# Three seven-product fours in each gate/up chunk, two of them with weight sums made by adding DMAs

### What is the reference?

```python
D_MODEL, D_FF, SEQ = 2048, 5632, 256

def swiglu(x, w_gate, w_up, w_down):
    return (jax.nn.silu(x @ w_gate) * (x @ w_up)) @ w_down

def second_block(x, ...):
    for i in range(DEPTH):          # DEPTH is 1
        x = x + 0.5 * swiglu(rmsnorm(x, ffn1_norm[i]), ffn1_w_gate[i], ffn1_w_up[i], ffn1_w_down[i])
        x = x + hybrid_mixer(rmsnorm(x, mix_norm[i]), ...)
        x = x + 0.5 * swiglu(rmsnorm(x, ffn2_norm[i]), ffn2_w_gate[i], ffn2_w_up[i], ffn2_w_down[i])
    return rmsnorm(x, final_norm)
```

### What does the change do?

The chunk order of the feed-forwards is now their own, with three fours in 22 groups in place of two in 20. The second four's outer sums are still made by VectorE. Those of the first ("early") and the third ("late") are made by GpSimd's DMAs: two write weight blocks into a buffer, and once these have landed, two more add weight blocks in place. The late sums use h_turned, and so follow the chunk's exchange in GpSimd's queue; the early ones of the next chunk follow behind. VectorE, where it made the outer sums, now waits for them to have landed. The four_right load of such a four brings one tile in place of two. A third set of combined activations is made ahead of the loop, and the loop on each engine runs over two chunks in five turns.

```diff
 CHUNK_ORDER = ([("left", k) for k in range(2, 7)] + four(0) + [("left", 7), ("right", 2)] + four(1)
                + [("right", k) for k in range(3, G_D)])
 CHUNK_GROUPS = len(CHUNK_ORDER)
-SUMS_PER_CHUNK = FOURS + 4 + 1
 LAST_FOUR = max(o for o, (kind, _) in enumerate(CHUNK_ORDER) if kind == "inner")
 TURNED_AT = len(CHUNK_ORDER) - 4
 LEFT_DONE = max(o for o, (kind, _) in enumerate(CHUNK_ORDER) if kind in ("left", "inner"))
+
+
+FFN_FOURS = 3
+SUM_KINDS = ("outer", "early", "late", "inner")
+
+
+def landed_four(k, outer):
+    return [(outer if part == "outer" else part, k) for part in FOUR_PARTS]
+
+
+FFN_ORDER = ([("left", k) for k in range(3, 7)] + landed_four(0, "early") + [("left", 7)] + four(1) + [("right", 3)]
+             + landed_four(2, "late") + [("right", k) for k in range(4, G_D)])
+FFN_CHUNK = len(FFN_ORDER)
+FFN_LAST_FOUR = max(o for o, (kind, _) in enumerate(FFN_ORDER) if kind == "inner")
+FFN_TURNED_AT = FFN_CHUNK - 3
+FFN_TURN = 2
+FFN_TURNS = (FF_CHUNKS - 1) // FFN_TURN
...
         h_turned, h_back = top, top + QUADS * TURN * 4
         h_turned, _ = place_at("h_turned", [P, CHUNK], F32, h_turned)
         h_back, _ = place_at("h_back", [P, CHUNK], F32, h_back)
-        four_hi, four_lo = (h[:, KF - 4 * FOURS // TILES:KF, :].rearrange("p k n -> p (k n)").rearrange(
-            "p (q i n) -> p q i n", q=FOURS, i=4) for h in (h_hi, h_lo))
+        four_hi, four_lo = (h[:, KF - 4 * FFN_FOURS // TILES:KF, :].rearrange("p k n -> p (k n)").rearrange(
+            "p (q i n) -> p q i n", q=FFN_FOURS, i=4) for h in (h_hi, h_lo))
+        early_tile = KF - 4 * FFN_FOURS // TILES - W // SEQ
+        early_all, _ = place_at("early_all", [P, KF * SEQ // W + 1, W], F32, region + early_tile * SEQ * 4)
+        early_sums = early_all[:, 0:KF * SEQ // W + 1:KF * SEQ // W, :]
         down_hi, down_lo = (a[:, KD - 2 * DOWN_FOURS:KD, :].rearrange("p k n -> p (k n)").rearrange(
             "p (q i n) -> p q i n", q=DOWN_FOURS, i=4) for a in (act_hi, act_lo))
         down_raw = h_sb[:].rearrange("p h n -> p (h n)").rearrange("p (q i n) -> p q i n", q=TILES, i=4)
         down_x = g_sb[:].rearrange("p h n -> p (h n)").rearrange("p (k n) -> p k n", n=SEQ)
         gfinal, top = place_at("gfinal", [P, D], F32, top)
         four_raw = h_turned[:].rearrange("p (q i n) -> p q i n", q=FOURS, i=4)
+        late_sums = h_turned[:].rearrange("p (t n) -> p t n", n=W)
         four_x = h_sb[:].rearrange("p h n -> p (h n)").rearrange("p (k n) -> p k n", n=SEQ)
 
 
...
 
                     before = place_of_load(n - RING, at.n["group"])
                     sp.wait_ge(lo_ready, at.target("group", before + 1 - at.n["group"]))
-                rows = w[k * TILES * P:(k + 1) * TILES * P, :].rearrange("(t p) n -> p t n", p=P)
+                half_place = kind_of(at.n["group"]) == "four_right" and kind_of(at.n["group"] + 1) in ("early", "late")
+                tiles = slice(1, 2) if half_place else slice(0, TILES)
+                rows = w[k * TILES * P:(k + 1) * TILES * P, :].rearrange("(t p) n -> p t n", p=P)[:, tiles, :]
                 main = width - (HEADS if extra is not None else 0)
                 cols = slice(col, col + main) if isinstance(col, int) else bass.ds(col, main)
-                sp.dma_start(raw[:, slot, :, 0:main], rows[:, :, cols]).then_inc(raw_in[slot], 16)
+                sp.dma_start(raw[:, slot, tiles, 0:main], rows[:, :, cols]).then_inc(raw_in[slot], 16)
                 if extra is not None:
                     sp.dma_start(raw[:, slot, :, main:width],
                                  rows[:, :, extra:extra + HEADS]).then_inc(raw_in[slot], 16)
...
                     pool.dma_start(back[quad * QUAD:(quad + 1) * QUAD].rearrange("p (a r) -> p a r", a=QUADS),
                                    blocks[n % 2][quad][:, :, 0:run]).then_inc(turn_landed, 16)
 
+            def landed_sums(dest, landed, w_gate, w_up, k, chunk, use):
+
+                cols = slice(chunk * W, (chunk + 1) * W)
+                even, odd = slice(2 * k * P, (2 * k + 1) * P), slice((2 * k + 1) * P, (2 * k + 2) * P)
+                pool.dma_start(dest[:, 0, :], w_gate[even, cols]).then_inc(landed, 16)
+                pool.dma_start(dest[:, 1, :], w_up[even, cols]).then_inc(landed, 16)
+                pool.wait_ge(landed, 64 * use + 32)
+                pool.dma_start(dest[:, 0, :], w_up[even, cols], accum_op=ALU.add).then_inc(landed, 16)
+                pool.dma_start(dest[:, 1, :], w_up[odd, cols], accum_op=ALU.add).then_inc(landed, 16)
+
+            def ffn(at_group, exchange_at, w_gate, w_up, use):
+
+                first, third = (next(k for kind, k in FFN_ORDER if kind == outer) for outer in ("early", "late"))
+                early_at = next(o for o, (kind, _) in enumerate(FFN_ORDER) if kind == "early")
+                pool.wait_ge(group_used, at_group + G_D)
+                landed_sums(early_sums, early_in, w_gate, w_up, first, 1, use)
+                for i in range(FF_CHUNKS):
+                    exchange(exchange_at + i, h_turned[:], h_back[:])
+                    if i + 1 < FF_CHUNKS:
+                        landed_sums(late_sums, late_in, w_gate, w_up, third, i + 1, use + i)
+                    if i + 2 < FF_CHUNKS:
+                        pool.wait_ge(lo_ready, at_group + 2 * G_D + i * FFN_CHUNK + early_at + 1)
+                        landed_sums(early_sums, early_in, w_gate, w_up, first, i + 2, use + i + 1)
+
             for i in range(5):
                 exchange(EX_MLA + i, mla_turned[i], mla_back[i])
             for i in range(4):
...
                 for j in groups(G_D, act_hi, act_lo):
                     pass
                 pe.wait_ge(four_ready, FOUR_READY["ffn1" if first_one else "ffn2"])
-                for i in at.loop(pe, FF_CHUNKS - 1, dict(group=CHUNK_GROUPS, unit=2, chunk=1, paired=1)):
-                    for j in paired(CHUNK_ORDER, act_hi, act_lo, four_hi, four_lo):
-                        if j == 3:
-                            h_turns()
+                for i in at.loop(pe, FFN_TURNS, dict(group=FFN_TURN * FFN_CHUNK, unit=2 * FFN_TURN, chunk=FFN_TURN,
+                                                     paired=FFN_TURN)):
+                    for turn in range(FFN_TURN):
+                        for j in paired(FFN_ORDER, act_hi, act_lo, four_hi, four_lo):
+                            if j == 3:
+                                h_turns()
                 for c in (0, 2):
                     for j in paired(DOWN_ORDERS[c // 2], h_hi, h_lo, down_hi, down_lo,
                                     ends_by_half=4 if not first_one and c else 0):
...
                     return
                 width = LAT2 if LAT2_FIRST <= m < LAT2_END else W
                 slot = m % RING
-                if kind_of(m) in ("outer", "inner"):
+                if kind_of(m) == "early":
+                    at.n["early"] += 1
+                    act.wait_ge(early_in, at.target("early", 0, 64))
+                    source = early_sums
+                elif kind_of(m) == "late":
+                    at.n["late"] += 1
+                    act.wait_ge(late_in, at.target("late", 0, 64))
+                    source = late_sums
+                elif kind_of(m) in ("outer", "inner"):
                     at.n["made"] += 1
                     act.wait_ge(sums_made, at.target("made"))
                     source = sums_at(m)[kind_of(m) == "inner"]
...
                 raw_filled(m)
                 raw_filled(m + 1)
                 dve.wait_ge(lo_ready, at.target("group", m - 1 - at.n["group"]))
+                if kind_of(m + 2) == "early":
+                    at.n["early"] += 1
+                    dve.wait_ge(early_in, at.target("early", 0, 64))
+                    return
+                if kind_of(m + 2) == "late":
+                    at.n["late"] += 1
+                    dve.wait_ge(late_in, at.target("late", 0, 64))
+                    return
                 nc.vector.tensor_tensor(sums_at(m)[0], raw_blocks[:, outer_tiles(m)[0], :],
                                         raw[:, load_index(m + 1) % RING, 0, :].unsqueeze(1).to_broadcast([P, TILES, W]),
                                         ALU.add).then_inc(sums_made, 1)
...
                     dve.wait_ge(turned, at.target("turn", 1))
                 dve.wait_ge(sums_made, at.target("made"))
                 outer, inner = sums_at(m)
-                sum_settled(nc.vector.tensor_tensor(inner[:, 0, :], outer[:, outer_tiles(m)[1], :],
+                t1 = outer_tiles(m)[1] if kind_of(m + 2) == "outer" else 0
+                sum_settled(nc.vector.tensor_tensor(inner[:, 0, :], outer[:, t1, :],
                                                     raw[:, load_index(m + 1) % RING, 1, :], ALU.add))
                 nc.vector.tensor_tensor(inner[:, 1, :], inner[:, 0, :], raw[:, load_index(m) % RING, 1, :],
                                         ALU.add).then_inc(sums_made, 1)
```

(91 more changed lines are left out.)

### What did one profiled run look like?

The page is one execution under the profiler, slowest core; times in us unless marked ns, Lnnn a source line. Parts: engine busy times, 40 slices in busy tenths (PEclk is TensorE's granted clock), DMA queues, the critical chain, the costliest instruction groups (busy, mean ns, idle before and its releaser), DMA issues.

```text
span 2562.7 us, 33112 instructions
## 1 busy us (share of the span) xinstructions
PE 2546.0 (99%) x11441; PEld 2111.1 (82%) x11441; DVE 1985.3 (77%) x2363; ACT 1341.0 (52%) x1563; POOL 203.2 (8%) x345
## 2 busy tenths in 40 slices
PE   9999999999999999999999999999999999999998
PEld 8888888888888888787878888888888888888887
DVE  7766675888888887787886667776678888888877
ACT  5554553555555555455554554555455555555544
POOL 0122110000000000001100410000100000000000
PEclk9999999999999999999999999999999999999999
DMA  7888786577776766768776677666767777776655
GB/s 218 249 263 234 220 238 193 178 223 228 222 228 221 227 208 205 222 202 256 243 228 207 188 230 214 213 213 206 241 197 223 223 228 222 229 218 233 205 189 180
DMA packets 280071, 561.55 MB, mean 219 GB/s; under 512 B 22827, under 2 KB 25785, under 8 KB 279721
## 3 DMA queue, kind: packets, MB, share of 16 engines
q1 hardware_dynamic: 257120, 489.61, 61.0%
q0 software_dynamic: 22208, 70.19, 9.1%
q10 hardware_dynamic: 648, 0.52, 0.1%
HBM read 526.02 MB, written 34.22 MB: 219 GB/s over the span
## 4 chain that ended last, share of the span: by engine, by line
PE 87%; DVE 6%; DMA 4%; issue 2%; ACT 1%; POOL 0%; SPq 0%; DVEq 0%; ACTq 0%; POOLq 0%
PE acc L734 30%; PE acc L847 16%; PE acc L850 16%; PE acc L854 16%; DVE wlo L1838 3%; DMA raw<-in_w_in 2%; PE tr L854 1%; PE tr L850 1%; PE tr L847 1%; DMA raw<-in_ffn_w_down 1%; PE s_ps L979 1%; PE o_ps L1003 1%; PE o_ps L854 1%; PE s_ps L847 1%; PE s_ps L854 1%
## 5 line engine op out<-in xcount | busy, mean ns | idle before, releaser
L1303 ACT ACTIVATE whi<-raw 128x1024 fp32r<-128x1024 f32 (+1 forms) x929 | 935.3, 1020 | 689.3 <-PE acc L854 293.9
L1838 DVE TENSOR_TENSOR wlo<-raw,whi 128x1024 fp32r<-128x1024 f32 (+1 forms) x929 | 1068.1, 1174 | 278.8 <-ACT whi L1303 264.0
L847 PE MATMUL acc<-whi,act_hi 128*128 128x512 f32 x1426 | 397.1, 389 | 1.7 <-DVE qkv_lo L1908 1.7
L854 PE MATMUL acc<-wlo,act_hi 128*128 128x512 f32 x1426 | 397.1, 389 | 0.2 <-DVE wlo L1838 0.2
L850 PE MATMUL acc<-whi,act_lo 128*128 128x512 f32 x1426 | 397.0, 389 | 0.0
L847 PEld LDWEIGHTS acc<-whi,act_hi 128*128 128x128 f32 x1426 | 267.6, 188 | 57.6 <-ACT whi L1303 2.1
L854 PEld LDWEIGHTS acc<-wlo,act_hi 128*128 128x128 f32 x1426 | 267.6, 188 | 56.1 <-DVE wlo L1838 0.6
L850 PEld LDWEIGHTS acc<-whi,act_lo 128*128 128x128 f32 x1426 | 267.7, 188 | 55.5
L734 PE MATMUL acc<-whi,act_hi 128*128 128x512 f32 (+1 forms) x832 | 228.9, 396 | 0.6 <-DVEq L1980 0.4
L734 PE MATMUL acc<-whi,act_lo 128*128 128x512 f32 (+1 forms) x832 | 221.5, 387 | 0.0
L734 PE MATMUL acc<-wlo,act_hi 128*128 128x512 f32 (+1 forms) x832 | 221.3, 387 | 0.0
(11 more groups left out here) (441 smaller groups left out, 2830.8 us busy)
## 6 DMA issues: line engine op xcount, KB each, us to landing
raw<-in_w_in SPq DMA_DIRECT2D x280, 512.0 KB, 4.6
raw<-in_ffn_w_gate SPq DMA_DIRECT2D x176, 512.0 KB, 4.6
raw<-in_ffn_w_up SPq DMA_DIRECT2D x176, 512.0 KB, 4.2
raw<-in_ffn_w_down SPq DMA_DIRECT2D x176, 512.0 KB, 4.6
raw<-in_w_out SPq DMA_DIRECT2D x64, 512.0 KB, 4.7
turn_dram<-h_turned POOLq DMA_DIRECT2D x25, 512.0 KB, 3.2
h_back<-turn_dram POOLq DMA_DIRECT2D x100, 128.0 KB, 4.6
raw<-in_w_sg_out SPq DMA_DIRECT2D x24, 512.0 KB, 4.3
```

The costliest lines, as they stand in the source:

```text
L847: nc.tensor.matmul(bank, left_hi, whi[:, slot, t, :], start=fresh, stop=False, skip_group_check=True)
L854: last = nc.tensor.matmul(bank, left_hi, wlo[:, slot, t, :], start=False, stop=uses[str(bank)] == o and t == TILES - 1, skip_group_check=True)
L1303: nc.scalar.activation(whi[:, slot, tiles, 0:width], source[:, tiles, 0:width], ACT.Copy).then_inc(hi_ready, 1)
L1838: nc.vector.tensor_tensor(wlo[:, slot, tiles, 0:width], split_source(m)[:, tiles, 0:width], whi[:, slot, tiles, 0:width].bitcast(F32), ALU ...
```

### How long did it take before?

| | |
|---|---|
| time, median of 3 runs | 2568.68 us (2564.56 to 2572.69) |
| the profiled execution's own time | 2564.46 us |
| its span in the profile | 2562.7 us |
| TensorE busy | 2546.0 us, 99% of the span |
| VectorE busy | 1985.3 us, 77% |
| ScalarE busy | 1341.0 us, 52% |
| GpSimd busy | 203.2 us, 8% |
| DMA | 561.55 MB, 219 GB/s over the span |

### Did it help?

The edit cost 3.9% of the run time.

The kernel with the change took 2670.37 us (median of 8 runs, 2665.52 to 2678.83) against 2571.72 us for the kernel before in the same comparison (8 runs): a ratio of 1.039, 95% interval 1.037 to 1.041. The profiled execution took 2675.0 us, with a span of 2672.9 us. The loss lies in the chunk loops of the two feed-forwards. The exchange issues from the close of chunk 0 to that of chunk 9 go from 507.64 to 937.03 us in the first (before, 507.74 to 887.11) and from 1967.54 to 2393.77 in the second (before, 1905.11 to 2285.91): 50.0 and 45.4 us more, 95 of the 110 us between the two spans. A chunk of the first takes 47.7 us, where the period before was 42.15 us and the forecast was 41.5.

What follows compares the result with a forecast made beforehand. TensorE was taken to bound the kernel: 0.68 us saved in each of 20 chunks, 13.6 us in all, gives 2555 us, and 3 us lost to fuller DMA queues makes 2558 us, range 2553 to 2594.

Steps and rivals of the forecast that it cites:

- the forecast: Feed-forward chunk loops: a chunk takes 41.5 us with the third four, where the period before was 42.15 us.
- What bounds the kernel: Gate/up chunk: TensorE bounds it, busy all 42.00 us; a third four saves 0.68 us in each of 20 chunks.
- VectorE's load: Each feed-forward chunk: VectorE gets about 2.0 us more work, 38.1 of 41.5 us, which still fits with thin slack.
- When the late sums land: Chunk opening about 587.5: late sums land near 609 us; anything after about 610.5 stalls TensorE.
- What lateness costs: Each chunk: sums landing near 613 us, past about 610.5, lose 2.3 us against 0.68 gained.
- The rival named beforehand: Late sums: adding transfers take twice 4.6 us or delay weight loads as much, about 2600 us; chance of slower 0.31.
- Fuller DMA queues: DMA queues, 0.71 busy, get some 1.5 MB more per chunk on 8.4: about 0.15 us a chunk, 3 us lost.

### Why was the prediction wrong?

The main cause of the slowdown: VectorE waited in each chunk for the late sums to land (the weight sums of the third four, which GpSimd's DMAs make by two writes and two adding transfers, behind the exchange that carries h_turned through DRAM to h_back), and TensorE starved behind it. VectorE waited 99.9 us for them in all. With these transfers left at the same place in the queue and of the same size, but made a chunk earlier into buffers of their own, the kernel took 2575.59 us in place of 2670.37, 1.0025 of the kernel before (1.0007 to 1.0043).

**What bounds the kernel.** The prediction had TensorE bound a chunk, and a third four (21 products in place of 24) save 0.68 us of it. Both were right. When the third four's sums were made a chunk earlier and spread out in time (2569.68 us), nine chunks of the first feed-forward took 41.6 us each, against 41.5 forecast; those of the second took 42.2, and 41.7 without the first of them.

**VectorE's load.** Forecast as 38.1 us a chunk; 37.7 us was measured. It fitted, but it was not free: after the wait VectorE was behind, and began the chunk's close (its work on the results at the chunk's end) 2.1 us after TensorE's end, where before it was 0.2. With the third four's sums made by VectorE itself (38.7 us a chunk, 2576.42 us in all), a chunk took 42.3 us, no better than before.

**When the late sums land: the step that failed.** The prediction put them at 17 us after the exchange's issue and 21.5 us after the chunk's opening, with some 1.5 us to spare. Measured in one chunk were 20.3 and 26.5 us. Of the 17 us, the 5.7 until GpSimd is through the exchange were right. What was mis-sized is the landing of each of the two pairs, taken from the median of the h_back transfers, 4.6 us: with the issue of the pair it made 5.7 us, and the writes took 7.6 us until the adding pair was issued, the adding pair 7.0 us until it had landed. The first write landed in 6.1 us and stood behind the exchange's own return in the same queue; issued ahead of it, it took 4.1 us and the kernel 2631.5 us. With plain writes in place of the adding pair, the second pair landed after 5.7 us, and the kernel took 2594.1 us. The Trainium skill, on its page "DMA: Bandwidth & Descriptors" in "Rules for kernel authors", says that an accumulating DMA reads its destination and writes it later. The runs fit that in one point: 5120 more packets on the software queue for the same bytes (40128 against 35008); what these packets carry, no run shows. Last, the exchange itself was issued 6.2 us after the chunk's opening, not 4.5, since VectorE closed the chunk late.

**What lateness costs.** The rival named beforehand was this very one, adding transfers that take too long, but at 2600 us. It counted a microsecond lost for each one late. In the run the chunk's time is the length of a ring: the late sums start when the last chunk closes, and the chunk closes a fixed time after they land, so no slack elsewhere takes anything up. Added up from the trace, with the landing as measured and all else as before, that ring is 42.7 us (20.3 to the landing, 1.4 until TensorE goes on, 16.5 of products, 0.2 and 4.3 for the close), only 1.2 more than the 41.5 forecast. VectorE's late close is in the ring too, with 1.9 us more, and so is the clock, with another 1.9: after 2.8 us without work the granted clock of the next stretch was 0.61, and products came 0.43 us apart in place of 0.23. That makes the 46.5 us of this chunk. Over the run TensorE was idle 97 us and not 17, and busy 30 us longer with fewer products. The Trainium skill, on its page "TensorE: Matmul & The Clock Gate" in Part 1, has the clock follow how busy the engine has lately been. The trace agrees in that this drop followed a wait, but in a chunk shortly after (699 to 746 us) a wait of 3.5 us was followed by no drop, and that chunk still took 46.98 us, with TensorE idle for 4.7 us of it.

**Fuller DMA queues.** Forecast as a loss of 3 us in all, from some 1.5 MB more on 8.4 MB a chunk (225 GB/s over 42.00 us, the rate before, make 9.5 MB). With the sums made a chunk earlier at the same place in the queue the kernel was 8 us over the one before, and not 13.6 under it, so some 22 us do go elsewhere. Of these, the last chunk of each feed-forward, which still waited for its late sums, accounts for about 4.7 us each (46.2 us against 41.5). In the profiled execution (5 us above the median) most of the rest lies in the second feed-forward: nine chunks of the first took 374 us against 379.4 before, but those of the second 387 against 380.8. The first of those nine alone took 48.5 us, and VectorE waited in it 3.3 and 2.7 us for loads of up weights. Why these loads came late there was not tested.

### What carries over to other kernels?

A transfer that starts when a stage closes and is needed within the next stage is part of a ring whose length is the stage's time: add up the ring from the trace, with each transfer's landing as it will be in that queue at that moment, and not with the median of other transfers. If it comes near the stage's time, give the data a buffer of its own and make it a stage earlier; here that took back 94 of 100 us with the same bytes. Being late can cost more than the lateness: here a ring that was 1.2 us too long grew by another 3.8 us, through an engine that fell behind and a lower clock. And before work is moved from one engine to the DMAs to save products, look at whether anything of it lands on the path that closes the ring.

### What did the runs show of the hardware that was not expected?

- The 256 KB transfers of up weights into h_turned, two in three of them adding, took a median of 6.5 us to land in four chunks, and 5.0 us where none of them added (6.6 and 4.5 over the whole runs); the software queue carried 40128 packets with adding and 35008 without, for the same 112.14 MB.
- A 256 KB write issued just behind the exchange's four 128 KB transfers took 6.1 us to land, just ahead of them 4.1 us.
- A wait of 2.8 us of TensorE was followed by some 3 us at half the product rate, with a mean granted clock of 0.61 from 628 to 632 us; a wait of 3.5 us some 95 us later was not.
